# Modulation products in four TensorE column groups, with 24 rows turned at once

**Profiler page.** How to read it: one execution, slowest core, us unless ns; L and a number is a source line. 1 busy time by engine, 2 the same in 40 slices (tenths; PEclk the granted TensorE clock), 3 DMA queues, 4 the chain that set the end, 5 groups by cost and what they waited for, 6 DMA issues and landing times.

```text
span 1827.6 us, 22096 instructions
## 1 busy us (share of the span) xinstructions
PE 1662.8 (91%) x7230; PEld 1223.7 (67%) x7230; DVE 1421.3 (78%) x1838; ACT 965.1 (53%) x1279; POOL 183.2 (10%) x78
## 2 busy tenths in 40 slices
PE   6856758979998898799999999999999999999997
PEld 2722323767886564677777777777777778777775
DVE  5999999554454342788888888888888988988887
ACT  1200001454443221477677677677677777677775
POOL 1136363000000000100100100100100100101000
PEclk9867879989999889799999999999999999999999
DMA  9774356324533232188889788798789788798770
GB/s 397 312 292 189 134 224 230 144 102 175 184 127 150 92 138 77 67 343 345 317 330 372 306 341 353 293 373 345 302 346 372 301 346 352 294 373 338 310 287 23
DMA packets 33866, 475.12 MB, mean 260 GB/s; under 512 B 4000, under 2 KB 4128, under 8 KB 4896
## 3 DMA queue, kind: packets, MB, share of 16 engines
q1 hardware_dynamic: 33824, 474.57, 65.8%
HBM read 473.51 MB, written 1.05 MB: 260 GB/s over the span
## 4 chain that ended last, share of the span: by engine, by line
PE 82%; DVE 15%; issue 2%; ACT 1%; DMA 0%; DVEq 0%; ACTq 0%
PE psum L1371 22%; PE psum L1372 21%; PE psum L1373 21%; DVE work L842 5%; PE psum L1331 2%; PE psum L1700 2%; DVE work L923 2%; PE psum L1404 2%; PE psum L1499 2%; PE psum L1668 2%; PE psum L1546 1%; DVE hT L1284 1%; PE psum L1566 1%; PE psum L1722 1%; DVE hsT L914 1%
## 5 line engine op out<-in xcount | busy, mean ns | idle before, releaser
L960 DVE TENSOR_TENSOR w_lo<-ring,w_hi 128x1024 fp32r<-128x1024 f32 x738 | 878.5, 1241 | 155.1 <-ACT w_hi L464 132.9
L464 ACT ACTIVATE w_hi<-ring 128x1024 fp32r<-128x1024 f32 x754 | 762.4, 1064 | 161.0 <-PE psum L1373 161.0
L1371 PE MATMUL psum<-w_hi,xe_hi 128*128 128x512 f32 x896 | 367.9, 411 | 12.9 <-DVE w_lo L960 6.7
L1373 PE MATMUL psum<-w_lo,xe_hi 128*128 128x512 f32 x896 | 355.2, 396 | 0.0
L1372 PE MATMUL psum<-w_hi,xe_lo 128*128 128x512 f32 x896 | 355.0, 396 | 0.0
L1371 PEld LDWEIGHTS psum<-w_hi,xe_hi 128*128 128x128 f32 x896 | 168.7, 188 | 90.2 <-DVE w_lo L960 45.9
L1373 PEld LDWEIGHTS psum<-w_lo,xe_hi 128*128 128x128 f32 x896 | 168.8, 188 | 40.7
L1372 PEld LDWEIGHTS psum<-w_hi,xe_lo 128*128 128x128 f32 x896 | 169.1, 189 | 35.2
L1371 PE MATMUL psum<-w_hi,e_hi 128*128 128x512 f32 x448 | 186.1, 415 | 0.0
L1372 PE MATMUL psum<-w_hi,e_lo 128*128 128x512 f32 x448 | 177.3, 396 | 0.0
L1373 PE MATMUL psum<-w_lo,e_hi 128*128 128x512 f32 x448 | 176.9, 395 | 0.0
(11 more groups left out here) (307 smaller groups left out, 1830.1 us busy)
## 6 DMA issues: line engine op xcount, KB each, us to landing
ring<-in_e_gu SPq DMA_DIRECT2D x112, 2048.0 KB, 8.9
ring<-in_e_dn SPq DMA_DIRECT2D x56, 2048.0 KB, 7.7
ring<-in_ada SPq DMA_DIRECT2D x28, 2048.0 KB, 12.3
ring<-in_ffn_gu SPq DMA_DIRECT2D x11, 2048.0 KB, 7.7
ring<-in_ffn_dn SPq DMA_DIRECT2D x5, 2048.0 KB, 7.6
ring<-in_w_out SPq DMA_DIRECT2D x4, 2048.0 KB, 9.9
ring<-in_w_in SPq DMA_DIRECT2D x2, 2048.0 KB, 30.4
ring<-in_wo SPq DMA_DIRECT2D x2, 2048.0 KB, 8.9
```

The source lines that it names most:

```text
L464: act.activation(w_hi[qn % 4][:, :], tile(n, i * QUARTER, QUARTER), ACT.Copy).then_inc(S("w_hi"), 1)
L960: ins = dve.tensor_tensor(w_lo[qn % 4][:, :], tile(n, i * QUARTER, QUARTER), w_hi[qn % 4][:, :], ALU.subtract)
L1371: pe.matmul(dst, hi, w_hi[qn % 4][:, o:o + BANK], start=first, stop=False)
L1373: return pe.matmul(dst, hi, w_lo[qn % 4][:, o:o + BANK], start=False, stop=last)
```

**Old kernel.**

- time, median of 3 runs (lowest to highest): 1828.85 us (1823.08 to 1834.81)
- span of the profiled execution: 1827.6 us
- mean granted TensorE clock, share of full: 0.946
- busy: PE, DVE, ACT, POOL: 1662.8, 1421.3, 965.1, 183.2 us
- DVE busy per 50 us, from 100 to 300 us: 48.98, 48.80, 49.02, 49.02 us
- PE busy in the same four stretches: 34.41, 31.31, 35.64, 37.48 us
- granted clock in them: 0.74, 0.71, 0.84, 0.84
- modulation tile, issue to landing (median of 28): 12.3 us
- first product with w_in begins (chain of waits): 47.98 us
- GpSimd product L677, 128 x 1024, x30 to 780 us: 79.9 us busy, 2693 ns each

**Computes.**

```python
c_act = jax.nn.silu(c)                                            # [1, 1024]
ada = jnp.einsum('bd,lde->lbe', c_act, ada_w) + ada_b[:, None, :]  # [2, 1, 6144]
shift, scale = jnp.split(c_act @ kv_ada_w + kv_ada_b, 2, axis=-1)  # 2048 more
...
sh_m, sc_m, g_m, sh_f, sc_f, g_f = jnp.split(ada[i], 6, axis=-1)
h = _modulate(_rmsnorm(x, norm_mix_pre[i]), sh_m, sc_m)           # x * (1 + scale) + shift
# S5 mixer: u = h @ w_in; v = B u; complex scan over the tokens; y = C s; gelu(y + d * u) @ w_out
```

**Modification.** All 28 modulation tiles go to TensorE. silu(c) is written into every 32nd column of a zeroed buffer `lanes`, so that a window of 32 columns puts c in the column of the tile's row and zeros elsewhere. Block k of a tile goes to the column group k mod 4 (32 PSUM partitions), and all rows of a set (tiles 0 to 3, then tiles 4 to 27) add up in one bank. ScalarE copies the bank once, and four matmuls with the selection matrix `lane_sel` add the four groups and turn the rows. Slices have three tiles each. VectorE's sums, their waits and the row by row copies are gone.

```diff
-PE_ADA = [[8], [11], [13], [16], [18], [20, 23], [25], [27]]
-DVE_ADA_SLICE = [[9, 10], [12], [14, 15], [17], [19], [21, 22], [24], [26]]
-DVE_ADA = [3, 4, 5, 6, 7] + [t for ts in DVE_ADA_SLICE for t in ts]
-EARLY_ADA = 3
-PE_ROWS = [0, 1, 2] + [t for ts in PE_ADA for t in ts]
+EARLY_ADA = 4
+ADA_SLICE = (ADA_TILES - EARLY_ADA) // KD
...
-        cact = sb("cact", KD)
-        rowbuf = sb("rowbuf", BANK, rows=1)
+        lanes = sb("lanes", (KD + 1) * LANE)
+        lane_sel = sb("lane_sel", LANE)
+        rowbuf = sb("rowbuf", BANK)
...
-            def ada_row(i, t):
-
-                act.wait_ge(*tile_done(AT["ada", t]))
+            def ada_rows(i, last):
+
+                act.wait_ge(*tile_done(AT["ada", last]))
                 if i >= 1:
                     act.wait_ge(S("ada_turned"), i)
-                act.activation(rowbuf[0:1, :], bank(6 + i % 2, 0, BANK, 0, 1), ACT.Copy).then_inc(S("ada_row"), 1)
+                act.activation(rowbuf[:, :], bank(6 + i), ACT.Copy).then_inc(S("ada_rows"), 1)
...
-            act.activation(cact[:, :], cols(vec, V_C, KD), ACT.Silu).then_inc(S("cact"), 1)
+            act.wait_ge(S("lanes_zeroed"), 1)
+            act.activation(lanes[:, :].rearrange("p (k s) -> p k s", s=LANE)[:, 0:KD, LANE - 1], cols(vec, V_C, KD), ACT.Silu
+                           ).then_inc(S("cact"), 1)
...
-                if k == 1:
-                    act.wait_ge(S("sum_turned"), len(sums))
...
+            dve.memset(lanes[:, :], 0.0).then_inc(S("lanes_zeroed"), 1)
+            dve.reduce_sum(lane_sel[:, :], ident.rearrange("p (q s) -> p s q", s=LANE), AX.X).then_inc(S("lane_sel"), 1)
...
-            def ada_sum(i, t, dst):
-
-                n = AT["ada", t]
-                tile_wait(dve, n)
-                link(dve.tensor_scalar(dst, tile(n, 0, BANK), cols(cact, 0), None, ALU.mult))
-                for k in range(1, KD):
-                    ins = dve.scalar_tensor_tensor(dst, tile(n, k * BANK, BANK), cols(cact, k), dst, ALU.mult, ALU.add)
-                    if k + 1 < KD:
-                        link(ins)
-                ins.then_inc(S("ada_summed"), 1)
-
-            dve.wait_ge(S("cact"), 1)
-            ada_sum(0, 3, sums[0])
-            ada_cols(0, 4, EARLY_ADA, 1)
+            ada_cols(0, EARLY_ADA, 1)
...
-                slice_sum(DVE_ADA_SLICE[k][0])
...
-            def ada(i, t):
+            def ada(t, first, last):
 
                 n = AT["ada", t]
-                if i >= 2:
-                    pe.wait_ge(S("ada_row"), i - 1)
                 tile_wait(pe, n)
+                b, i = (6, t) if t < EARLY_ADA else (7, t - EARLY_ADA)
                 for k in range(KD):
-                    mm = pe.matmul(bank(6 + i % 2, 0, BANK, 0, 1), cols(cact, k), tile(n, k * BANK, BANK),
-                                   start=(k == 0), stop=(k == KD - 1))
+                    p0 = LANE * (k % 4)
+                    o = k * LANE + LANE - 1 - i
+                    mm = pe.matmul(bank(b, 0, BANK, p0, p0 + LANE), cols(lanes, o, LANE), tile(n, k * BANK, BANK),
+                                   start=(first and k < 4), stop=(last and k >= 4))
                 mm.then_inc(S("tile_used"), 1)
-                if i >= 1 and i != EARLY_ADA:
-                    ada_turn(i - 1)
-
-            def ada_turn(i):
-
-                pe.wait_ge(S("ada_row"), i + 1)
+
+            def ada_turn(i, t0, t1):
+
+                pe.wait_ge(S("ada_rows"), i + 1)
+                pe.wait_ge(S("lane_sel"), 1)
+                dst = bank(5, 4 * t0, 4 * (t1 - t0)).rearrange("p (t c) -> p c t", c=4)
                 for c in range(4):
-                    mm = pe.matmul(bank(5, PE_ROWS[i] * 4 + c, 1), rowbuf[0:1, c * P:(c + 1) * P], ones[0:1, 0:1],
+                    mm = pe.matmul(dst[:, c, :], cols(rowbuf, c * P, P), cols(lane_sel, 0, t1 - t0),
                                    start=True, stop=True)
                 mm.then_inc(S("ada_turned"), 1)
-
-            def sum_turn(i, src):
-
-                pe.wait_ge(S("ada_summed"), i + 1)
-                for c in range(4):
-                    mm = pe.matmul(bank(5, DVE_ADA[i] * 4 + c, 1), cols(src, c * P, P), cols(ones, 0),
-                                   start=True, stop=True)
-                mm.then_inc(S("sum_turned"), 1)
...
-            for i in range(1, len(sums)):
-                sum_turn(i, sums[i])
-            i = EARLY_ADA
             for k in range(KD):
                 if k + 1 < KD:
                     v(k + 1)
-                sum_turn(DVE_ADA.index(DVE_ADA_SLICE[k][0]), part_sum)
-                for n_, t in enumerate(PE_ADA[k]):
-                    ada(i, t)
-                    i += 1
-                    if n_ == 0:
-                        for t in DVE_ADA_SLICE[k][1:]:
-                            sum_turn(DVE_ADA.index(t), part_sum)
+                for t in range(EARLY_ADA + ADA_SLICE * k, EARLY_ADA + ADA_SLICE * (k + 1)):
+                    ada(t, t == EARLY_ADA, t == ADA_TILES - 1)
                 y(k)
-            ada_turn(i - 1)
+            ada_turn(1, EARLY_ADA, ADA_TILES)
 
             for i in range(4):
                 if i == 1:
```

More of the change, by code:

```diff
@@ L27 @@
 CHUNK = 128
-WORK = 14000
+WORK = 13880
 HEADS, NOPE, ROPE, VD = 8, 128, 64, 128
@@ L56 @@
 C_STEP = 672
+LANE = 32
 C_N = 800
@@ L152, in build @@
     AT = {(w, i): n for n, (w, i, _) in enumerate(TILES)}
-    SUMMED = [AT["ada", t] for t in DVE_ADA]
     def tile_done(n):
-        if n in SUMMED:
-            return S("ada_summed"), SUMMED.index(n) + 1
-        return S("tile_used"), n + 1 - sum(m < n for m in SUMMED)
+        return S("tile_used"), n + 1
     with ctx:
@@ L229, in build @@
         turns, mag, cf_re, cf_im = (m.take(PAIRS) for _ in range(4))
-        part_sum = m.take(BANK)
-        q = [cols(part_sum, i * PAIRS, PAIRS) for i in range(8)]
+        q = [m.take(PAIRS) for _ in range(8)]
         half_pi = m.take(1)
         carry = m.take(6 * PAIRS_KT)
-        sums = [cols(g_im, 0, BANK), cols(g_im, BANK, BANK), tabs[1][0], tabs[1][1], cols(g_im, 0, BANK)]
         rot = [cols(xn, 0, 1024), cols(xn, 1024, 1024), cols(hsT, 0, 1024)]
@@ L405, in _ @@
             act.activation(q[5], q[3], ACT.Sin, scale=0.5).then_inc(S("theta_sin"), 1)
-            for t in range(EARLY_ADA):
-                ada_row(t, t)
+            ada_rows(0, EARLY_ADA - 1)
             act.wait_ge(S("mcol0"), 1)
@@ L436, in _ @@
             act.activation(cn_re, c_re, ACT.Copy, scale=-1.0).then_inc(S("c_negated"), 1)
-            i = EARLY_ADA
+            for k in range(1, KD):
+                tables(k)
             for k in range(KD):
-                if k + 1 < KD:
-                    tables(k + 1)
-                for t in PE_ADA[k]:
-                    ada_row(i, t)
-                    i += 1
-            for k in range(KD):
+                if k == KD - 1:
+                    ada_rows(1, ADA_TILES - 1)
                 act.wait_ge(S("y_skip"), k + 1)
@@ L639, in _ @@
                 with act.If(j < n_items):
-                    act.activation(silu_tab, cols(cact, 0), ACT.Silu)
+                    act.activation(silu_tab, cols(ones, 0), ACT.Silu)
                     swiglu("e", 1, E_GROUPS, e_hi, e_sg, N0, Q_EXP, j)
@@ L746, in modulate, with ada_cols @@
                                       cols(adaC, shift + k), ALU.mult, ALU.add).then_inc(S("mod_dve"), 1)
-            def ada_cols(t, n, rows, sums_):
-                dve.wait_ge(S("ada_turned"), rows)
-                dve.wait_ge(S("sum_turned"), sums_)
+            def ada_cols(t, n, turned):
+                dve.wait_ge(S("ada_turned"), turned)
                 link(dve.tensor_tensor(cols(adaC, 4 * t, 4 * (n - t)), bank(5, t * 4, 4 * (n - t)),
@@ L873, in _ @@
                 dve.wait_ge(S("bb"), i + 1)
-            for i in range(1, len(sums) - 1):
-                ada_sum(i, DVE_ADA[i], sums[i])
             dve.wait_ge(*tile_done(AT["w_in", 1]))
@@ L884, in _ @@
             dve.wait_ge(S("rope_tab"), 2)
-            dve.wait_ge(S("sum_turned"), 1)
-            ada_sum(len(sums) - 1, DVE_ADA[len(sums) - 1], sums[-1])
             shape = [P, PAIRS_KT, 2, CHUNK]
@@ L893, in skip @@
                                          bank(4, 0, T), ALU.mult, ALU.add).then_inc(S("y_skip"), 1)
-            def slice_sum(t):
-                dve.wait_ge(S("sum_turned"), DVE_ADA.index(t))
-                ada_sum(DVE_ADA.index(t), t, part_sum)
             for k in range(KD):
@@ L950, in _ @@
                                           ).then_inc(S("rotated_dve"), 1)
-                for t in DVE_ADA_SLICE[k][1:]:
-                    slice_sum(t)
                 if k >= 1:
@@ L973, in _ @@
             split(Q_OUT, AT["w_out", 0], 4)
-            ada_cols(4, ADA_TILES, ADA_TILES - len(DVE_ADA), len(DVE_ADA))
+            ada_cols(EARLY_ADA, ADA_TILES, 2)
             for dst, scale, gain in ((8, A_SCF, V_FFNPRE), (16, 48 + A_SCM, V_MIXPRE + 8), (24, A_KV + 8, V_KVNORM),
@@ L1393, in _ @@
```

(5 more changed lines are left out.)

**Forecast.** VectorE was taken to bound the kernel before the w_out products. Savings of 79 us in the slices and about 8 us ahead of them made 87, taken as 80 for TensorE and slot waits: 1749 us, range 1722 to 1795 us.

**Outcome.** The kernel now needs 5.1% less time.

The changed kernel takes 1738.88 us (median of 4 runs, 1735.88 to 1740.44), the kernel before 1828.55 us (1823.08 to 1834.81) beside it. The ratio is 0.9494, with a 95% interval from 0.9472 to 0.9517: 89.7 us less. The profiled run, the quickest of the four with 1735.88 us, has a span of 1734.1 us and a mean granted clock of 0.959.

A forecast was written before the change was run, and what follows sets the result against it.

The forecast's parts named there:

- VectorE bounds the slices, and the sums are on its path: State-space slices: VectorE busy 49 of every 50 us from 100 to 300 us, 114.3 us of it for modulation products alone.
- A slice takes 20 us once they are gone: One state-space slice without VectorE's products: 11.1 us rotations, 6.9 us scans and carry, plus skip and hand-overs, against 29.9 us before.
- Eight times the shorter slice saves 79 us: All eight state-space slices: each goes from 29.9 to 20 us, 79 us saved in all.
- The start comes 8 us earlier, as far as the loads keep up: Ahead of the slices: four quick tiles replace three slow ones of 7 us, about 8 us earlier.
- TensorE needs 2 to 3 us for a tile and 18 us for a slice, just under the limit: TensorE in a slice: three tiles take 9 us, with y about 8 and v 18 us, just under the slice's 20.
- The discount of 7 us: Whole kernel: saving taken as 80 us, not 87, as TensorE's load in the slices and slot waits may lose some.
- If groups did not overlap: Slices, strongest way to the other side: TensorE needs about 32 us a slice, kernel 1838 us; chance of slower 0.05.

**Why the prediction was right.**

The main cause of the measured gain: VectorE was the engine that set the pace of the eight state-space slices, and its sums for the modulation stood on the path. With eleven such sums put back as dead work beside the new TensorE tiles, the slices took 240.1 us, against 165.5 us in the changed kernel and 239.1 us in the kernel before, and the kernel 1816.99 us against 1738.88 us; slice by slice the kernel with the dead work and the kernel before differ by at most 0.3 us. The overlap of the column groups is what lets TensorE take the work: with all blocks in one group three tiles took 20.72 us instead of 5.36 us, TensorE was busy in the whole slice, and the kernel took 1808.56 us. Of the 89.7 us measured, the slices account for 73.6 us and the start for 13.4 us by the two profiles. The other 2.7 us are less than what the unchanged rest of the program differs by between kernels (1495.2 to 1506.0 us).

The prediction, 1749 us in a range from 1722 to 1795 us, held, and so did its mechanism; its two largest terms were both off and made up for each other. It added 79 us for the slices and 8 us for the start, 87 us, and the profiles show 73.6 and 13.4 us, 87.0 us as well. That the sums agree is luck. In the steps below v and y are the products that TensorE makes ahead of and behind a slice's scans.

- **VectorE bounds the slices, and the sums are on its path.** Right, as the dead work showed. The 114.3 us named for the multiply-adds are those of all sixteen sums, of which eleven stood in the slices; the 79 us below do not rest on them.
- **A slice takes 20 us once they are gone: 11.1 us of rotations, 6.9 us of scans, 2 us for the rest.** Right in size, 20.27 us, but not in its parts. The rotations take 11.1 us (128.15 to 139.26 us). The scans and carry take 8.8 us (139.26 to 148.05 us): the first eight scans take 4.83 us beside GpSimd's phases, where they took 2.55 us behind a VectorE sum, when GpSimd's phases (the angles for the sine tables) were over. Behind them only 0.4 us is left to the next slice, where 2 us had been allowed. So the total is close because two errors offset each other. The price had been read from a slice with a sum, where GpSimd's phases ran beside that sum; without the sum they run beside the scans and slow them, and the forecast had nothing for that.
- **Eight times the shorter slice saves 79 us.** The term was 5 us too large: 73.6 us. The first slice, in which GpSimd does nothing, took only 13.9 us (73.42 to 87.36 us), but the last needs 29.7 us (209.24 to 238.94 us), because y and the gelu of the last slice stand behind its scans and GpSimd's products; the price of 20 us, read in the middle, had been taken for all eight.
- **The start comes 8 us earlier, as far as the loads keep up.** The term was mis-sized: 13.4 us. Four tiles are done at 30.6 us, TensorE then waits for the load of w_in, and w_in begins at 38.59 us instead of 47.98 us, 9.4 us earlier. With all blocks in one group it began at 52.24 us. The other 4 us lie between the start of w_in and the first rotation, 38.8 us before and 34.8 us after: VectorE's fifth sum stood there in the chain of waits, from 80.98 to 86.13 us, and the prediction had left it out. No run put this sum back.
- **TensorE needs 2 to 3 us for a tile and 18 us for a slice, just under the limit.** The direction was right, the room was larger than said. A tile takes 1.8 us. The overlap was taken as nearly fourfold from 16 records of v in 1.15 us; half of the 7.03 us that 16 records of twice the width took is 3.5 us, so that row shows about threefold, and the column groups reached 3.9. With two column groups instead of four three tiles took 10.49 us, and the kernel was as fast within the spread, 1740.61 us, though the tiles then stood in the chain of waits of the last slice. The discount of 7 us taken for this term and for slot waits was not needed.
- **If groups did not overlap, a slice would take 32 us and the kernel 1838 us, slower than before.** The condition did not hold, and the price was too high: with all blocks in one group the slice took 26.20 us and the kernel 1808.56 us. A TensorE without pauses makes y in 4.41 us, not in 8, at a granted clock of 1.00, the 2.4 GHz level, and a tile 6.9 us, close to the 7 us that the sum used.

The Trainium skill, "TensorE: Matmul & The Clock Gate", section "Part 3: Packing small matmuls — row/col tiling", gives a measured speedup of 2.38 for three column tiles with 512 moving columns. The traces here agree with overlap of that kind and show 20.72 / 5.36 = 3.9 for four column groups.

What bounds the slices now, as far as the traces show, is VectorE beside GpSimd. In the changed kernel the first slice, in which GpSimd does nothing, took 13.9 us, and those in the middle 20.3 us. The busy time of each engine in these two stretches (us, PE, PEld, DVE, ACT, POOL, granted clock, DMA share, GB/s):

```profile
73.00:87.00 14.00, 7.83 (x60) 2.69 (x56) 13.30 (x28) 1.77 (x4) 0.00 (x0) 0.63 0.53 204
...
128.00:148.40 20.40, 14.39 (x104) 5.14 (x100) 20.12 (x31) 1.87 (x3) 15.58 (x8) 0.83 0.77 310
```

VectorE is busy throughout in both, with nearly the same instructions. Two operations of the rotations, whose inputs both lie in SBUF, take 3.19 us in place of 1.24 us, and some scans take over 1 us in place of 0.4 us; that is about 6 us a slice. In the kernel with the dead work the second slice had most of its rotations in a pause of GpSimd, from 108.9 to 127.6 us, and there the same operation took 1.24 us again. The Trainium skill, "SBUF — State Buffer", section "SBUF: two separate sides", has VectorE and GpSimd share one pair of ports under an exclusive lock, over which a VectorE operation with both inputs in SBUF contends with a GpSimd operation that reads SBUF. The trace agrees in that the operations of the same size with one input in PSUM keep their 1.14 to 1.22 us. No run here took GpSimd's work away, so what a slice would then take is not shown.

**What to carry to other kernels.**

Where one engine is busy throughout a stage and another sits idle for part of it, price the moved work by its pace where it will run, side by side, and not by the mean duration of its records: 448 records of 620 ns kept TensorE busy for 53.9 us. For a product with few output columns, spread the contraction blocks over column groups of TensorE and add the groups up in the turn that is needed anyway; as many groups as bring it under the pace of the stage are enough, two here, where three tiles took 10.49 us and the kernel 1740.61 us. Take the first and the last pass of a pipelined stage apart from the mean: the last slice still took 29.7 us here when those in the middle took 20.3 us.

**What the runs showed of the hardware that was not expected.**

- **Column groups seem to be fed out of the order of the program.** With neighbouring matmuls in the same group, 48 records took 5.41 us, as with rotating groups (5.36 us), and four started every 0.43 us, where with a single group one started every 0.43 us. It is one run, and a record does not name its group. The Trainium skill, "TensorE: Matmul & The Clock Gate", section "The mechanism", says that matmuls start and end in the order of the program and are never reordered. The starts here do not fit that for matmuls of different column groups, and the measurement decides.
- **A busier TensorE got a higher clock.** The granted clock was 0.83 in a slice of the changed kernel, with pauses between its products, 0.92 with two groups, and 1.00 with one group, when TensorE had not paused. 1.00 is the 2.4 GHz level throughout, the others a mix with the 1.2 GHz level. During the tiles themselves it was 1.00 in all three; the lower clock fell on the rest of the slice, where y took 4.41 us with one group.
